# Nine modulation pieces summed over features by VectorE during the attention's in-projection, and gated-unit products placed ahead of the latent loop

### What does this kernel compute?

```python
def second_block(x, c, w_mod, b_mod, ...):
    h = x
    cond = jax.nn.silu(c)                                  # (1, 1024)
    mod = cond @ w_mod[layer] + b_mod[layer]               # w_mod: 1024 x 6144
    shift1, scale1, gate1, shift2, scale2, gate2 = jnp.split(mod[:, None, :], 6, axis=-1)
    u = rms_norm_2(h, norm1_g[layer]) * (1.0 + scale1) + shift1
    xs, q, ckv, qi, ki, wi, ga, gb = split_cols(u @ w_in[layer], IN_SIZES)
    y_ssm = s5_branch(xs, ...)        # ends in z = y @ w_glu + b_glu; val * sigmoid(gate): the gated unit
    y_att = dsa_branch(q, ckv, qi, ki, wi, w_uk, w_uv) @ w_attn_proj[layer]   # the latent attention
    merged = jax.nn.sigmoid(ga) * y_ssm + jax.nn.sigmoid(gb) * y_att
    h = h + gate1 * (merged @ w_out[layer])
    u2 = rms_norm_2(h, norm2_g[layer]) * (1.0 + scale2) + shift2
    ffn = (jax.nn.silu(u2 @ w_ffn_gate[layer]) * (u2 @ w_ffn_up[layer])) @ w_ffn_down[layer]
    h = h + gate2 * ffn
    return rms_norm_2(h, final_g)
```

### What does the change do?

Nine of block 2's pieces (24 to 27 and 31 to 35) leave TensorE's eight-fold sums. VectorE multiplies each of the eight 512-column rows of a piece by its feature's condition value (one for each partition) and adds them up (`sum_pieces`); what is left, a sum over 128 partitions, is done for five and then four pieces at once by TensorE (`sum_features`), and turned in one transpose (`turn_features`). Group 0 stands on VectorE while TensorE computes the attention's in-projection, group 1 ahead of VectorE's copies of the turned heads. The weights of all nine are loaded between the attention's weights, and pieces 21 to 23 move behind them, ahead of the output weights. The router of the second mixture has no pieces left, nor has the stretch before and behind the latent loop. Five gated-unit products are done ahead of that loop, and the others five steps sooner in it.

```diff
-ROUTER1 = ((24,), (25, 26), (27,))
+SUMMED = ((24, 25, 26, 27, 31), (32, 33, 34, 35))
+SUM_AT = ((512, 1536, 4096, 4608, 5120), (2048, 2560, 3072, 3584))
-MIDDLE = [18, 19, 20, None, None, None, None, None, 21, 22, 23, None, None, 24, 25, 26, 27]
+MIDDLE = [18, 19, 20, None, 24, 25, 26, None, 27, None, 31, None, None, 32, 33, 34, 35, 21, 22, 23, None, None]
+BEFORE_BIAS = 20
-LATENT = range(31, 36)
+GLU_AHEAD = 5
...
+            def sum_features(g):
+                pe.wait_ge(sem("pieces_summed"), sum(len(ps) for ps in SUMMED[:g + 1]))
+                def emit(b):
+                    last_i = len(SUMMED[g]) - 1
+                    for i in range(last_i + 1):
+                        for j in range(4):
+                            last = pe.matmul(b[32 * j:32 * j + 32, 0:P], strip[:, 7 - i:39 - i],
+                                             piece_sum(g, i)[:, j * P:(j + 1) * P],
+                                             start=(i == 0), stop=(i == last_i), tile_position=(0, 32 * j))
+                    return last
+                group("a", emit)
+                mark(f"features{g}")
+            def turn_features(g):
+                pe.wait_ge(a_free, marks[f"features{g}"][1])
+                group("a", lambda b: transposes(b, [(0, summed_rows[g])]))
+                mark(f"features_turned{g}")
...
-            token_out(n + 2, "v", lambda k, t: H[:, k, t * P:(t + 1) * P], 4, 256)
-            channel_out(n + 3, "a", lambda k: H[:, k, :], KD, 512, TOK)
-            token_out(n + 4, "a", lambda k, t: H[:, k, t * P:(t + 1) * P], 4, 512)
+            token_out(attn_chunk[2], "v", lambda k, t: H[:, k, t * P:(t + 1) * P], 4, 256)
+            sum_features(0)
+            channel_out(attn_chunk[3], "a", lambda k: H[:, k, :], KD, 512, TOK)
+            turn_features(0)
+            token_out(attn_chunk[4], "a", lambda k, t: H[:, k, t * P:(t + 1) * P], 4, 512)
...
             scores(0)
+            sum_features(1)
             for u in range(18):
                 if u < 15:
                     scores(u + 1)
+                if u == 0:
+                    turn_features(1)
...
-            moe(1, 2, ROUTER1)
+            moe(1, 2)
...
-            for p in LATENT[:4]:
-                piece_step(p)
-            turn_piece(34)
-            mark("latent_pieces")
             latent_query(0)
+            for i in range(GLU_AHEAD):
+                glu(0, i)
             latent_score(0)
             for u in range(16):
...
-                glu(u // KD, u % KD)
+                if u + GLU_AHEAD < 16:
+                    glu((u + GLU_AHEAD) // KD, (u + GLU_AHEAD) % KD)
...
-            piece(35)
-            turn_piece(35)
...
+            def sum_pieces(g):
+                for i, p in enumerate(SUMMED[g]):
+                    n = piece_chunk(p)
+                    wt, o = chunk(n, KD, 512), piece_sum(g, i)
+                    dv.wait_ge(slot_loaded[n % RING], 16 * (n // RING + 1))
+                    do(dv.tensor_scalar(o, wt[:, 0, :], cond2_s[:, 0:1], None, ALU.mult))
+                    for k in range(1, KD - 1):
+                        do(dv.scalar_tensor_tensor(o, wt[:, k, :], cond2_s[:, k:k + 1], o, ALU.mult, ALU.add))
+                    dv.scalar_tensor_tensor(o, wt[:, KD - 1, :], cond2_s[:, KD - 1:KD], o, ALU.mult, ALU.add) \
+                        .then_inc(sem("pieces_summed"), 1)
+
+            sum_pieces(0)
             dv.wait_ge(sem("angle_done"), 3)
...
             dv.tensor_copy(cond2_pad[:, :, 2:3], cond2_s.unsqueeze(2)).then_inc(sem("s5_expanded"), 1)
+            sum_pieces(1)
             for j in range(4):
                 b = full()
                 taken(dv.tensor_copy(qc_t[:, j, :], b[:, 0:SEQ]))
...
-            dv.wait_ge(a_free, marks["latent_pieces"][1])
-            add_bias(2, "b_mod", 2, 5)
-            scales(2, 4)
...
+            def slot_read(n):
+                if n in summed_by:
+                    sp.wait_ge(sem("pieces_summed"), summed_by[n])
+                    return
+                v, a = read_by[n]
+                sp.wait_ge(v_full, v)
+                if a:
+                    sp.wait_ge(a_full, a)
```

More of the change, by code:

```diff
@@ L109, in weight_chunks @@
     nothing = [None] * 2
-    after = nothing + pieces[28:31] + w_in[:1] + nothing + w_in[1:5] + nothing + w_in[5:] + pieces[31:35]
+    after = nothing + pieces[28:31] + w_in[:1] + nothing + w_in[1:5] + nothing + w_in[5:]
     after += cols(w["w_ssm_glu_2"][0], [0, 1024, 2048])
-    after += cols(w["w_attn_proj_2"][0], [0, 1024]) + pieces[35:] + cols(w["w_out_2"][0], [0, 512, 1024])
+    after += cols(w["w_attn_proj_2"][0], [0, 1024]) + cols(w["w_out_2"][0], [0, 512, 1024])
     edges = list(range(0, FFN, 512)) + [FFN]
@@ L162, in two_blocks @@
         expert_at = sb("expert_at", NE, I32)
+        strip, sum_rows = sb("strip", 40), sb("sum_rows", P)
         banks = ctx.enter_context(nc.psum_tensor("bank", [P, 8 * 512], F32))
@@ L211, in piece_chunk, with piece_sum @@
                 return conv_chunk(5) + 2 + p - 12
-            if p < 28:
-                return start["middle"] + MIDDLE.index(p)
-            return start["after"] + (2 + p - 28 if p < 31 else 16 + p - 31 + 3 * (p == 35))
+            if p in CHAIN:
+                return start["after"] + 2 + p - 28
+            return start["middle"] + MIDDLE.index(p)
+        attn_chunk = [start["middle"] + j for j, p in enumerate(MIDDLE) if p is None]
+        summed_by = {piece_chunk(p): i + 1 for i, p in enumerate(SUMMED[0] + SUMMED[1])}
+        summed_rows = (b3[:, 384:512], sum_rows[:, :])
+        def piece_sum(g, i):
+            return b3[:, SUM_AT[g][i]:SUM_AT[g][i] + 512]
         cond_pad, cond2_pad = v3(sm, 72, KD, 32), v3(par, PARAM_AT["c_im"][0], KD, 32)
@@ L633, in piece_step @@
                 piece(p)
-                if p not in (EARLY + len(EARLY_SUMMED), LATENT[0]):
+                if p != EARLY + len(EARLY_SUMMED):
                     turn_piece(p - 1)
+            def sum_features(g):
[14 more added lines that the diff above has]
+                mark(f"features_turned{g}")
             def early_pieces(a, b):
@@ L742, in _ @@
             spread_inverse("ln1", TOK)
-            n = start["middle"] + 3
-            channel_out(n, "a", lambda k: H[:, k, 0:SEQ], KD, 512, SEQ, lambda k: made_by(1, k))
-            token_out(n + 1, "v", lambda k, t: H[:, k, t * P:(t + 1) * P], 2, 512)
+            channel_out(attn_chunk[0], "a", lambda k: H[:, k, 0:SEQ], KD, 512, SEQ, lambda k: made_by(1, k))
+            token_out(attn_chunk[1], "v", lambda k, t: H[:, k, t * P:(t + 1) * P], 2, 512)
             turn_pieces(NORM1[:2])
             turn_piece(NORM1[2])
-            token_out(n + 2, "v", lambda k, t: H[:, k, t * P:(t + 1) * P], 4, 256)
-            channel_out(n + 3, "a", lambda k: H[:, k, :], KD, 512, TOK)
-            token_out(n + 4, "a", lambda k, t: H[:, k, t * P:(t + 1) * P], 4, 512)
+            token_out(attn_chunk[2], "v", lambda k, t: H[:, k, t * P:(t + 1) * P], 4, 256)
[3 more added lines that the diff above has]
+            token_out(attn_chunk[4], "a", lambda k, t: H[:, k, t * P:(t + 1) * P], 4, 512)
             mark("attention_in")
@@ L810, in _ @@
                     scores(u + 1)
+                if u == 0:
+                    turn_features(1)
                 if u < 2:
                     piece(21 + u)
+                if u == 1:
+                    pe.wait_ge(a_free, marks["features_turned1"][1])
                 if u == 2:
@@ L825, in _ @@
             for j in range(2):
-                channel_out(n + 8 + j, "a", lambda k: o_t[:, k, :], KD, 512, SEQ)
+                channel_out(attn_chunk[5 + j], "a", lambda k: o_t[:, k, :], KD, 512, SEQ)
             mark("y_attn")
             norm_sums(2, SEQ)
-            moe(1, 2, ROUTER1)
+            moe(1, 2)
             pe.wait_ge(sem("moe_done1"), 1)
@@ L839, in _ @@
             turn_piece(29)
+            mark("chain_pieces")
             n = start["after"] + 5
@@ L907, in glu @@
                 if m == 0:
-                    loaded(n + 20 + j)
-                wt = chunk(n + 20 + j, 4, 1024)
+                    loaded(n + 16 + j)
+                wt = chunk(n + 16 + j, 4, 1024)
                 def emit(b):
@@ L919, in glu @@
                 if m == KD - 1:
-                    done_with(n + 20 + j)
+                    done_with(n + 16 + j)
                 mark(f"glu{j}")
@@ L975, in _ @@
             pe.wait_ge(a_free, marks["values"][1])
-            channel_out(n + 22, "v", lambda k: atto[:, k, :], 4, 1024, SEQ)
-            piece(35)
-            turn_piece(35)
-            mark("last_pieces")
-            n += 14
+            channel_out(n + 18, "v", lambda k: atto[:, k, :], 4, 1024, SEQ)
+            n += 9
             pe.wait_ge(sem("merged"), 1)
@@ L1321, in _ @@
             step(dv.memset(b3[:, :], 0.0))
+            step(dv.memset(strip[:, :], 0.0))
             dv.wait_ge(sem("params"), 32)
             done()
+            step(dv.memset(strip[:, 7:8], 1.0))
```

(48 more changed lines are left out.)

### What does the profiler show before the change?

The page is one execution under the profiler, slowest core; times in us unless marked ns, Lnnn a source line. Parts: engine busy times, 40 slices in busy tenths (PEclk is TensorE's granted clock), DMA queues, the critical chain, the costliest instruction groups (busy, mean ns, idle before and its releaser), DMA issues.

```text
span 1993.6 us, 56691 instructions
## 1 busy us (share of the span) xinstructions
PE 1775.0 (89%) x23868; PEld 1227.3 (62%) x23869; DVE 1016.0 (51%) x2422; ACT 418.9 (21%) x838; POOL 559.6 (28%) x423
## 2 busy tenths in 40 slices
PE   7999989999999997999989966666669989999998
PEld 4544456656666664645766744444447767788887
DVE  3798156666676677247255633333347985110001
ACT  2001242211111214115342211111113224110001
POOL 0000026766766772001034523222257000100000
PEclk9999989999999998999989988888889899999999
DMA  9854177999999999514289999999996264433320
GB/s 364 323 207 169 42 264 324 429 428 429 410 430 411 430 428 392 194 46 158 85 330 417 430 429 428 429 428 428 429 409 218 102 234 171 169 127 127 129 104 21
DMA packets 109379, 574.31 MB, mean 288 GB/s; under 512 B 4977, under 2 KB 10225, under 8 KB 84593
## 3 DMA queue, kind: packets, MB, share of 16 engines
q1 hardware_dynamic: 108720, 570.72, 71.3%
q10 hardware_dynamic: 576, 2.43, 0.3%
HBM read 572.08 MB, written 1.05 MB: 287 GB/s over the span
## 4 chain that ended last, share of the span: by engine, by line
PE 64%; DMA 25%; DVE 7%; issue 2%; ACT 2%; SPq 1%; DVEq 0%; ACTq 0%
PE bank L355 25%; DMA ring<-in_expert_w_up 16%; PE bank L569 14%; DMA ring<-in_expert_w_down 8%; PE bank L541 4%; PE bank L999 4%; PE bank L519 3%; PE bank L616 3%; DVE b L1059 2%; PE bank L426 1%; ACT b L1879 1%; PE bank L915 1%; DVE b L1685 1%; DVE h_t L1059 1%; PE bank L718 1%
## 5 line engine op out<-in xcount | busy, mean ns | idle before, releaser
L569 PE MATMUL bank<-ring,b 128*32 128x128 f32 (+1 forms) x13600 | 517.8, 309 | 129.2 <-DMA ring<-in_expert_w_gate 67.1
L569 PEld LDWEIGHTS bank<-ring,b 128*32 128x32 f32 x13600 | 398.9, 115 | 302.5 <-issue 152.6
L1059 DVE TENSOR_TENSOR h_t<-h_t,bank 128x512 f32<-128x512 f32 (+1 forms) x696 | 349.5, 563 | 307.8 <-PE bank L541 307.8
L355 PE MATMUL bank<-h_t,ring 128*128 128x256 f32 (+1 forms) x1600 | 427.0, 429 | 5.9 <-ACT h_t L1879 5.9
L1879 ACT ACTIVATE b<-bank 128x256 f32<-128x256 f32 (+4 forms) x371 | 142.1, 400 | 1267.4 <-PE bank L569 742.3
L355 PEld LDWEIGHTS bank<-h_t,ring 128*128 128x128 f32 x1600 | 308.9, 194 | 117.6 <-issue 78.7
L2308 POOL TENSOR_SCALAR b<-b 128x1024 f32<-128x1024 f32 (+1 forms) x85 | 195.1, 2295 | 58.3 <-POOL b L2316 33.6
L2316 POOL TENSOR_TENSOR b<-b 128x512 f32<-128x512 f32 (+1 forms) x85 | 88.8, 1045 | 404.7 <-PE bank L541 404.7
L541 PE MATMUL bank<-b 32*128 32x512 f32 (+1 forms) x1392 | 171.0, 562 | 8.2 <-DVE h_t L1059 4.7
L1059 DVE TENSOR_TENSOR b<-b,bank 128x128 f32<-128x128 f32 (+3 forms) x124 | 49.9, 406 | 233.4 <-PE bank L355 155.1
L2311 POOL TENSOR_TENSOR b<-b,b 128x1024 f32<-128x1024 f32 (+1 forms) x85 | 161.4, 1899 | 7.1
(11 more groups left out here) (306 smaller groups left out, 1438.0 us busy)
## 6 DMA issues: line engine op xcount, KB each, us to landing
ring<-in_expert_w_gate SPq DMA_DIRECT2D x64, 2048.0 KB, 18.4
ring<-in_expert_w_up SPq DMA_DIRECT2D x64, 2048.0 KB, 20.7
ring<-in_expert_w_down SPq DMA_DIRECT2D x64, 2048.0 KB, 20.9
ring<-in_ada_w SPq DMA_DIRECT2D x24, 2048.0 KB, 14.1
ring<-in_w_mod SPq DMA_DIRECT2D x12, 2048.0 KB, 11.3
ring<-in_w_in SPq DMA_DIRECT2D x6, 2048.0 KB, 10.8
ring<-in_w_ffn_gate SPq DMA_DIRECT2D x5, 2048.0 KB, 8.5
ring<-in_w_ffn_up SPq DMA_DIRECT2D x5, 2048.0 KB, 7.7
```

What stands on the lines that cost most here:

```text
L355: last = pe.matmul(o, lhs(k), rhs(k), start=(k == 0), stop=(k == nk - 1))
L569: last = pe.matmul(b[32 * m:32 * m + 32, 0:width], lhs[:, k, :], rhs[:, k, m * width:(m + 1) * width], start=(k == 0), stop=(k == nk - 1), ...
L1059: return dv.tensor_tensor(o, a, b, op)
```

### How long did it take before?

| | |
|---|---|
| time, median of 3 (lowest to highest) | 1992.66 us (1990.78 to 1993.06) |
| span of the profiled execution | 1993.6 us |
| TensorE / VectorE / ScalarE / GpSimd busy | 89% / 51% / 21% / 28% |
| attention in-projection, 795 to 897 us | TensorE 100.6 us busy, VectorE 41.4 us |
| DMA in 795 to 835 and in 835 to 897 us | 216 and 69 GB/s |
| expert loop of the second mixture, 1060 to 1480 us | TensorE 304 us busy, DMA 427 GB/s |
| VectorE takes the scores of latent steps 0 and 1 | at 1644.57 and 1646.73 us |
| longest shares of the chain that ended last | TensorE 64%, DMA 25%, VectorE 7% |

### What happened to the run time?

Change in run time: +0.3%.

The kernel became slightly slower: 2000.17 us (median of 8) against 1991.62 us, ratio 1.003, 95% interval 1.002 to 1.0041. By this ratio, which the rest goes by, it is about 6 us where 7.6 us less were forecast (the two medians alone are 8.55 us apart). One of the eight executions after took 2950.22 us at a mean granted clock of 0.553; it is in a slow state and is left out of the ratio. The span of the profiled execution is 1996.5 us (before: 1993.6 us).

A forecast was written before the change was run, and what follows sets the result against it. TensorE was taken to bound block 1's in-projection and the latent loop, DMA the second mixture. Attention +4.5, router -1.4, stream -2, mask -1.1, loop -5 and last piece -2.6 sum to -7.6 us: 1985 us, range 1978 to 1992.

The forecast's parts named there:

- The attention, forecast +4.5 us: Block 1's attention: a late first group of sums plus added TensorE products and transposes, together +4.5 us.
- the five sums of the first group 1.5 us late: Attention in-projection: five pieces take 29.5 us against 28.04 us of VectorE idle, 1.5 us late, felt by TensorE.
- 3 us of added work on TensorE: Attention: the summing products and transposes on TensorE add an estimated 3 us.
- four take 23.6 us against 23.2 idle, hidden because TensorE is late too: Ahead of the attention's head copies: four pieces on VectorE fit its idle time, at no cost.
- the forecast's strongest rival: Attention weights waiting in the ring and late sums stack to some 15 us before expert stream: about 2000 us; slower 0.11.
- The router, forecast -1.4 us: Second router: four pieces leave, but VectorE's choice of experts sets the stretch, so only -1.4 us.
- The second mixture's expert stream, forecast -2 us: Second mixture's loop start: six expert chunks already in the ring where 2.5 MB were missing, worth -2 us.
- Block 2, forecast -8.7 us: Around the latent loop: pieces gone at the mask -1.1, five faster loop steps -5, last piece gone -2.6 us.
- VectorE's 1.10 us wait behind the mask: At 1632.5 us: removing TensorE's pieces gives 1.1 us, and five products fill the room.
- forecast -5: Latent loop: five steps, 6.66 us a pair before, then run at VectorE's 2.2 to 2.3 us, -5 us.
- -2.6, as forecast: Behind the latent loop: the last piece, 1.93 us, and its turning leave the path, -2.6 us.

### Why was the prediction wrong?

**Main cause.** VectorE's second group of sums ended 6 us too late for TensorE, because VectorE had idled 7.42 us at a wait that the change brought along: its copy of the rotated keys waited for a transpose placed behind a projection of 27.73 us. With that one wait put behind the second group, and ahead of the copies only a wait until TensorE has read the first group, the kernel took 0.9992 of the time before instead of 1.003, and its attention (in-projection to the last piece behind the attention loop) 202.5 us instead of 210.4 (before the change: 195.2).

**The attention, forecast +4.5 us, measured +15.2 us.** The forecast had the five sums of the first group 1.5 us late, the four of the second hidden, and 3 us of added work on TensorE. The failing step is "four take 23.6 us against 23.2 idle, hidden because TensorE is late too". The length was right (23.7 us, 879.5 to 903.2), and so was the 23.2 us of idle time before the change. But idle time that ends at a fixed point is usable only if the engine reaches its start when it did before, and VectorE came 7 us later: the prediction priced the new sums and not the new wait. The 15.2 us divide by runs. Moving the wait gives back 7.9. Leaving out six of the eight products of each sum gives another 2.8: the late first group holds up the copies that free banks for the last key/value tiles (TensorE waits 3.23 us where it had waited 1.35), and the 32 products behind that wait start at half clock, 8.58 us against 7.17. The lateness was forecast at 1.5 us; the half clock was not priced. The last 4.5 us stayed even with the short sums: some 3 us of them are TensorE's sum products and transposes, as forecast (1.30, 0.27, 1.08 and 0.33 us with TensorE at full clock). In that kernel TensorE also waits 1.25 us for ScalarE, which copies out the second group's sums; how much of the remaining 1.5 us this wait makes was not tried. Neither DMA nor ring order, the forecast's strongest rival, did it: the longest wait of the sums for a chunk was 0.4 us.

**The router, forecast -1.4 us, measured +0.3 to +0.7 us** in the kernels with the change. The step that failed is that taking the pieces away shortens this stretch: the piece ahead of the router's logits had filled the time in which the other engines finished the norm, and it had also stood where the clock was low. The granted clock falls from 1.00 to 0.50 within the norm in both kernels (at about 1002 us before, at about 1015 after). Before, the piece ran at half clock (3.64 us, where the same 64 products take 1.95 at full clock), and the clock was back at 1.00 by 1009 us for the logits. After, TensorE waits 3.43 us with the clock at 0.50, and the logits run at half clock. Before, in TensorE's timeline:

```profile
1005.08 3.64 PE L616 MATMUL bank<-ring,par 128*32 128x128 f32 x64
1008.65 2.11 PE L444 MATMUL bank<-h_t,par 128*64 128x128 f32 x32
```

After:

```profile
1015.95 0.71 PE L399 MATMUL bank<-b,pick 32*128 32x64 f32 x8 [1.02 <-DVE b L1158]
1020.08 3.68 PE L455 MATMUL bank<-h_t,par 128*64 128x128 f32 x32 [3.43 <-DVE h_t L1134]
```

**The second mixture's expert stream, forecast -2 us, measured -0.9 to -1.8 us.** Right in its mechanism: the ring was full ahead of the loop. The DMA queue's timeline after:

```profile
918.00 1.16 SPq L2431 DMA_DIRECT2D ring<-in_expert_w_gate  x1
919.26 3.30 SPq L2431 DMA_DIRECT2D ring<-in_expert_w_up  x1
922.66 0.54 SPq L2431 DMA_DIRECT2D ring<-in_expert_w_down  x1
980.82 0.33 SPq L2431 DMA_DIRECT2D ring<-in_expert_w_gate  x1
995.34 0.33 SPq L2431 DMA_DIRECT2D ring<-in_expert_w_up  x1
1009.16 0.33 SPq L2431 DMA_DIRECT2D ring<-in_expert_w_down  x1
1041.03 0.34 SPq L2480 DMA_DIRECT2D ring<-in_expert_w_gate  x1
```

Six chunks were asked for by 1009 us, against two by 998 and the next at 1009, 1016, 1018 and 1023 before. But nothing could be asked for between 1009 and 1041 us, so a stream that moves 427 GB/s for the length of the loop gained only what six slots hold beyond what they held before.

**Block 2, forecast -8.7 us, measured -7.3 us.** The parts hold: VectorE's 1.10 us wait behind the mask is gone (the pieces on TensorE started at 1632.5 us and ended at 1642.1, about when the mask did); the loop from the first score taken to the attention projection went from 54.2 to 50.1 us (-4.2, forecast -5); from that projection's end to the output products' start it went from 5.5 to 2.9 us (-2.6, as forecast). The output products gained 1.7 us that were not forecast (27.91 against 29.59 us), and this is clock, not work: TensorE waits 2.9 us ahead of them in both kernels, but in the profile before they ran at 0.50 from 1719 to 1722 us, and in the four profiles of kernels with the change they took 27.91 each. Why the clock fell in the one and not in the others was not tried. Most of block 2's gain hangs on the order of the gated-unit products: with all sixteen back in the loop block 2 took 5.8 us longer, part of it because that loop starts at half clock. The attention projection lost 2.2 us: 16.29, against 14.08 before and 14.10 with all products back in the loop. The last five steps of the loop, which hold no gated-unit product any more, leave TensorE waiting, and the projection behind them starts at half clock (granted 0.73 in 1703.7 to 1712.0 us). In the kernel with six of the eight products of each sum left out it took 14.10 in spite of the same order in the loop, with the clock at 1.00, so this is not paid in every execution.

The misses add up: attention 10.7 us (7.9 of them the one wait), router 1.7, stream 0.3 and block 2 1.4 turn the forecast -7.6 us into +6.5, and the measured ratio of 1.003 is +6.0. Moving the one wait doesn't rescue the forecast: at 0.9992 (interval 0.9983 to 1.0001) the kernel is 1.6 us below the time before by its ratio, not 7.6.

### What carries over to other kernels?

Work moved into an engine's idle time has to be priced with the waits that come with its buffers: look at what each new wait is really released by, and how much work stands between the event that is needed and the event that is named. A wait on the last reader is enough; a wait on a later evacuation took away the slack that the move had counted on. And filler work in front of a critical product may be worth its place: if other engines set the time there, taking it away saves nothing, and if the clock is low there (granted 0.50 ahead of the router's logits), it is the critical product that runs at half clock instead of the filler.

### What did the runs show of the hardware?

TensorE's granted clock fell from 1.00 to 0.50 during waits of only a few microseconds, or in light work. In the 6.16 us wait for the second group it was 1.00 up to 902 us and 0.50 from 903: eight transposes took 1.97 us, against 1.04 ahead of the wait. In the 3.23 us wait for the first group it fell at 831 us, and the 32 products behind it took 8.58 us; before the change, behind a wait of 1.35 us, it stayed at 1.00 and they took 7.17. In the norm of the second router it fell among short groups of products with waits of at most 1.16 us, ahead of the 3.43 us wait: the logits took 3.68 us, against 2.11 before the change, when they ran at a granted clock of 0.92. The length of the wait does not decide it alone: ahead of the output products TensorE waited 2.89 us before the change and 2.90 after; the clock fell right behind the first of these waits (granted 0.50 from 1719 us) and stayed at 1.00 behind the second. The Trainium skill, TensorE: Matmul & The Clock Gate, section "What's actually happening", describes two levels of 1.2 and 2.4 GHz, set by how busy the engine has been; the granted 0.50 and 1.00 of these stretches agree.

VectorE's multiply-add with a scalar for each partition took 752 ns over 512 float32 columns, whether its input was a ring slot that DMA had just filled or another buffer (746 to 758 ns in the convolution's taps). A plain product of two 512-column operands took 0.69 us in the same timeline. The Trainium skill, VectorE: DVE Perf Modes, section "The TRN2 errata", gives 691 ns for a float32 tensor_tensor of 512, and the trace agrees.
